# Sixteen of the 32 dots that the combine makes of fetched expert rows move to the expert part before it

## The edit

One constant is halved. `SOON`, `dots_by`, `rows_by`, `late_by` and `adds_by` follow from it: the expert part fetches 112 rows of u and makes 112 dots (46 in the first 80 tiles as before, 66 in place of 50 in the last 48), and the combine fetches 16 rows of u and makes 16 dots, one in each of the groups 1 to 16. The rows of v that the combine fetches and adds stay 128, spread over groups 1 to 31 by the new counts.

```diff
 DOTS_FROM, EARLY_DOTS = 22, 46
 DOT_COST = 1.25
 NSLOT = PH * TOPK
-LATE = 32
+LATE = 16
 SOON = NSLOT - LATE
 LATE_BY = 16
```

## The program it belongs to

```python
    def expert_chunk(args):
        xc, ic, gc = args
        act = jax.nn.gelu(jnp.einsum('cd,chkd->chk', xc, u_experts[ic]).astype(F32), approximate=False)
        wgt = (gc * act).astype(xc.dtype)
        return jnp.einsum('chk,chkd->cd', wgt, v_experts[ic])
...
    return x + gate2 * peer_ffn(h2, w_q, sub_keys, u_experts, v_experts)
```

## The kernel as it stood

| what | value |
|---|---|
| median of 3 runs | 1969.96 us (1963.08 to 1975.21) |
| the profiled execution's own time | 1967.47 us |
| its span in the profile | 1965.6 us |
| PE busy | 1860.4 us (95%) |
| PEld busy | 1628.9 us (83%) |
| DVE busy | 1532.8 us (78%) |
| POOL busy | 774.7 us (39%) |
| ACT busy | 723.2 us (37%) |
| moved by DMA | 526.24 MB, mean 268 GB/s |

### Its profile

One profiled execution on the slowest core, in us unless ns is written; L12 is line 12 of the kernel. 1 busy time (PEld: TensorE's weight loads), 2 busy tenths in 40 slices (PEclk: granted clock), 3 DMA queues, 4 the chain that ended last, 5 costly groups with the idle time before them and its releaser, 6 DMA issues. The chain is left out here.

```text
span 1965.6 us, 27970 instructions
## 1 busy us (share of the span) xinstructions
PE 1860.4 (95%) x10180; PEld 1628.9 (83%) x10180; DVE 1532.8 (78%) x2281; ACT 723.2 (37%) x969; POOL 774.7 (39%) x485
## 2 busy tenths in 40 slices
PE   5999979999899899989999999999989999999996
PEld 5888767777778888889999999999868888888885
DVE  7656367775447588999884599999778888888888
ACT  3322234444333322323333356655532333333331
POOL 0000096000041002557787677878443434333330
PEclk9999989999999999989999999999999999999998
DMA  8899277878482352669999989999999999999993
GB/s 303 281 312 331 89 211 225 250 222 268 155 283 65 69 106 50 154 178 244 275 248 267 265 243 304 302 325 317 334 391 390 391 390 391 390 391 389 391 392 126
DMA packets 305207, 526.24 MB, mean 268 GB/s; under 512 B 20282, under 2 KB 210283, under 8 KB 300524
## 3 DMA queue, kind: packets, MB, share of 16 engines
q1 hardware_dynamic: 268268, 391.10, 64.7%
q0 software_dynamic: 36864, 134.23, 19.7%
HBM read 438.75 MB, written 85.99 MB: 267 GB/s over the span
## 5 line engine op out<-in xcount | busy, mean ns | idle before, releaser
L123 PE MATMUL u_s<-h_hi,u_hi 128*128 128x384 f32 x1024 | 354.6, 346 | 23.8 <-POOL u_lo L1943 19.8
L125 PE MATMUL u_s<-h_hi,u_lo 128*128 128x384 f32 x1024 | 345.3, 337 | 0.0
L124 PE MATMUL u_s<-h_lo,u_hi 128*128 128x384 f32 x1024 | 345.1, 337 | 0.0
L123 PE MATMUL v_o<-v_v_hi,v_w_hi 128*128 128x512 f32 x768 | 301.8, 393 | 11.3 <-DVE v_w_lo L2197 6.7
L124 PE MATMUL v_o<-v_v_lo,v_w_hi 128*128 128x512 f32 x768 | 301.2, 392 | 0.0
L125 PE MATMUL v_o<-v_v_hi,v_w_lo 128*128 128x512 f32 x768 | 301.1, 392 | 0.0
L1943 POOL TENSOR_TENSOR u_lo<-u_ut,u_hi 128x1024 fp32r<-128x1024 f32 x79 | 196.8, 2492 | 100.9 <-ACT u_hi L1723 100.8
L123 PEld LDWEIGHTS u_s<-h_hi,u_hi 128*128 128x128 f32 x1024 | 194.0, 189 | 35.6 <-POOL u_lo L1943 22.3
L124 PEld LDWEIGHTS u_s<-h_lo,u_hi 128*128 128x128 f32 x1024 | 194.7, 190 | 0.0
L125 PEld LDWEIGHTS u_s<-h_hi,u_lo 128*128 128x128 f32 x1024 | 194.2, 190 | 0.0
L1395 POOL DMA_INDIRECT rows_buf<-in_u_experts_dram,few_idx x111 | 155.2, 1398 | 70.8 <-DMA v_gt<-expert_gates 48.7
(11 more groups left out here) (346 smaller groups left out, 4105.8 us busy)
## 6 DMA issues: line engine op xcount, KB each, us to landing
u_raw<-in_u_experts_dram SPq DMA_DIRECT2D x160, 256.0 KB
v_raw<-in_v_experts_dram SPq DMA_DIRECT2D x74, 512.0 KB
v_slot<-in_v_experts_dram SPq DMA_DIRECT2D x54, 512.0 KB
expert_acts<-u_ao SPq DMA_DIRECT2D x64, 384.0 KB
u_raw<-turned_experts SPq DMA_DIRECT2D x96, 256.0 KB
expert_gates<-u_gs SPq DMA_DIRECT2D x12, 2048.0 KB
v_gt<-expert_gates SPq DMA_DIRECT2D x30, 768.0 KB
w_in_raw<-in_w_in_dram SPq DMA_DIRECT2D x17, 1024.0 KB, 11.5
```

Source lines behind the costliest of these rows:

```text
L123: nc.tensor.matmul(out, w[0], x[0], start=first, stop=False)
L124: nc.tensor.matmul(out, w[0], x[1], start=False, stop=False)
L125: return nc.tensor.matmul(out, w[1], x[0], start=False, stop=last)
```

## A guess before measuring

The prediction took VectorE, nearly full beside TensorE, to bound the last 48 expert tiles and TensorE to bound the combine. It summed 1970 + 13 - 4 = 1979 us, range 1967 to 1991 us.

## Timing with the edit

Slower: a run takes 0.82% more time than it did.

| | before | changed |
|---|---|---|
| median of 7 runs each, us | 1967.7 (1963.08 to 1975.21) | 1983.64 (1978.71 to 1991.44) |
| ratio, 95% interval | | 1.0082 [1.0066, 1.0099] |
| span of the profiled execution, us | 1965.6 | 1976.8 |

The kernel became slower by 0.82%, about 16 us, which is clear of the noise. The profiled execution of the changed kernel is the fastest of its seven, so the two traces hold 11.2 us of the 16.

The account below looks back on a forecast made before the run.

Parts of the forecast that it names:

- both terms: Expert part loses 13 us from 16 more dots and fetches; combine, shedding them, gives back about 4 us.
- VectorE's work becomes 283.3 us, which no longer fits: Last 48 expert tiles: 16 more dots of 1.21 us add 19.4 us to VectorE, beyond the 276 us stretch.
- busy for only 216.9 of 276 us, so it should follow: Last 48 expert tiles: GpSimd has room to issue 16 more fetches; no time was added for them.
- +13 us for the expert part: Growth taken for the last 48 expert tiles, between 7.3 and 19.4 us, from VectorE's added dots.
- its two bounds, 7.3 and 19.4 us: Expert-part growth if all of VectorE's 12.1 us of idle time can be filled, or if none can.
- -4 us forecast: Combine: TensorE sets the pace, so the 19.4 us VectorE sheds returns only about 4 us.
- The strongest way to the other side, at 1956 us: Combine held by transfers at 391 GB/s gives back 21.5 us, expert part costs 7.3; no separate chance given.

## Afterwards

### Why the prediction was right in its time and wrong in its cause

The kernel took 1983.6 us, where 1979 us were forecast with a range of 1967 to 1991 us. As a change it was +16 us, from 1967.7 us, where +9 was forecast from 1970. The direction and the place of both terms held: the expert part, which now makes 16 more fetches and dots, lost, and the combine, which sheds them, gave a little back. The reason for the loss did not hold. The loss fell in the gated tiles, the last 48 tiles of the expert part, where the 16 fetches and dots went.

**The main cause.** The kernel became slower because 16 more fetches of 0.52 MB, 8.4 MB in all, went into the gated tiles, beside the loads of the expert tiles that TensorE's next product needs. The packets of that stretch already took 0.98 of the time of the 16 DMA engines. With the 16 fetches and dots left out of the expert part the kernel took 0.9969 of the time before; with the 16 fetches alone put back, and no dot made of them, it took 1.0068, nearly the 1.0082 of the change. With the bytes of such a fetch cut from 0.52 MB to 8 KB and the same kind of instruction issued, it took 0.9985; so the traffic is worth 1.0068 - 0.9985 = 0.83%, or 16 us. Plain loads of the same size in the same places cost 1.0051 - 0.9969 = 0.82%, the same. ScalarE's wait for the expert tiles says how: 18.8 us before, 39.6 us changed, 43.7 us with fetches alone, and 17.2 us with narrow fetches. It is passed on: ScalarE makes the high half of the tile, GpSimd from it the low half, and TensorE, which needs both, was idle for 17.0 us in the gated tiles where it had been idle for 5.2, and then ran in part at a lower granted clock (0.66 in 1210 to 1220 us, where it had been 1.00).

**The step that failed: "VectorE's work becomes 283.3 us, which no longer fits".** This step added 19.4 us of dots to VectorE's busy time of 263.9 us in 276 us, and took what did not fit as the loss. VectorE's busy time in the gated tiles of the changed kernel was 264.4 us in 292.4 us, not 283.3. With 16 dots added and no fetch, the kernel took 1962.6 us, ratio 0.9974 against 0.9969 without them: 0.05%, which the intervals cannot tell from nothing. The busy time had held waiting. The match tensor, one of the two that VectorE builds for each tile, took 1.22 us when GpSimd ran no subtraction and 2.29 us when it began under one. With the dots added and no fetch, the 48 matches took 92.4 us in place of 104.3, and the stretch did not grow; in the changed kernel the booked waiting of match and hot tensor fell by 19.0 us against 19.5 us of dots. The sign of it stood in the profile before: one and the same instruction between 1215 and 3340 ns long.

**The step that was missing: the fetches as transfers.** The prediction weighed the 16 fetches only as work of GpSimd, "busy for only 216.9 of 276 us, so it should follow". That part was nearly right: the issues alone (narrow fetches) cost 0.9985 - 0.9969 = 0.16%, about 3 us, inside the intervals. But the row of the gated tiles that the prediction quoted also said that the packets took 0.98 of the time of all 16 DMA engines in that stretch, at 299 GB/s. Beside the 391 GB/s of the combine, 299 may look like room. It was not: in 1160 to 1400 us the rate rose from 312 to 319 GB/s only, in which the queue of the fetches moved 5.8 MB more and that of the loads 4.0 MB less, and the stretch grew by 17.9 us. The Trainium skill has a rule for this in "DMA: Bandwidth & Descriptors", section "Issuing engines are not separate DMA queues": transfers started by different engines run on the same 16 DMA engines and interleave. These runs agree: with full fetches issued by GpSimd, ScalarE waited 43.7 us for tiles that SP had asked for, and with narrow ones 17.2 us.

**The size of the loss.** The forecast had +13 us for the expert part. The traces show 285.2 - 267.3 = 17.9 us from the first to the last copy of the gates, and by the ratios it is 1.0082 - 0.9969 = 1.1%, about 22 us. Step by step from the kernel without the 16 fetches and dots, the issue gives 0.16%, the bytes 0.83% and the dots 0.14% of it. The forecast came close only because its two bounds, 7.3 and 19.4 us, happened to lie about where the traffic put it.

**The combine: -4 us forecast, -6 us measured.** This term held in kind. The change in the combine alone gave 0.9969 [0.9954, 0.9983], 6 us. From the start of the last copy of the gates to the end of the kernel, it was 559.5 us before and 552.8 us after. Half of these 6.7 us lie at the very end: before, VectorE came late to it, with six fetched rows of v to add in the last group; now it has five, and waits for TensorE. The changed kernel's timeline shows the wait, in brackets:

```profile
1954.49 1.22 DVE L2254 TENSOR_TENSOR v_acc<-v_o,v_gate 128x1024 f32<-128x1024 f32 x1 [3.44 <-PE v_o L125]
```

From the start of TensorE's last matmul to the end of the kernel it was 15.3 us before and 11.9 us after. The rest, about 3 us, is in the combine ahead of that and was not isolated.

**The strongest way to the other side, at 1956 us, was rightly held unlikely.** It took the combine to be held by its transfers, at 391 GB/s. Then leaving out 8.4 MB should give 21.5 us, and it gave 6, though the DMA share had been 1.05 in 1500 to 1600 us. The waits of ScalarE in the combine turned over without moving the pace. Before, 1430 to 1970 us:

```profile
ACT v_v_hi L2148 <- PE v_o L125: 117.6, 29, 7.1
ACT v_v_hi L2148 <- DMA v_raw<-in_v_experts_dram: 115.0, 20, 16.4
...
ACT v_v_hi L2148 <- DMA v_slot<-in_v_experts_dram: 96.7, 13, 11.6
```

After:

```profile
ACT v_v_hi L2148 <- PE v_o L125: 256.0, 28, 11.0
...
ACT v_v_hi L2148 <- DMA v_raw<-in_v_experts_dram: 36.3, 8, 13.1
ACT v_v_hi L2148 <- DMA v_slot<-in_v_experts_dram: 36.2, 9, 10.9
```

ScalarE's waits for tiles of v to land fell from 211.7 to 72.5 us, and those for TensorE rose from 117.6 to 256.0 us; TensorE made 443 matmuls in 1500 to 1600 us before and 442 after.

**What stays open.** The effects of the dots (0.05% alone, 1.0082 - 1.0068 = 0.14% beside the fetches) and of the issue (0.16%) are smaller than the intervals. Whether the fetched rows delay the expert tiles by the bytes they take or by standing ahead of them in the engines' queues was not separated; both go away with the bytes. Why the engines show a share near 1 at 299 GB/s in the gated tiles and at 391 GB/s in the combine was not measured either.

### What to carry to other kernels

Work that is moved takes its transfers along, so they belong in the sum for the stretch it goes to. Neither GB/s nor DMA share gives their price by itself. The rate misleads: 299 GB/s in one stretch and 391 GB/s in the other went with a share near 1 in both. The share alone does not say that a stretch is held: 8.4 MB more cost 16 us in the gated tiles, at a share of 0.98, and 8.4 MB less gave back about 6 us in the combine, at 1.05. It took the run with the fetches alone to tell. Before busy time is added up, compare the shortest and the mean length of one instruction: what lies between them can be waiting, and here it took up 16 dots without a loss that could be measured.

### What the runs showed of the hardware that had not been expected

- Match tensors of 128x2048 bf16, with two SBUF inputs, that VectorE began under GpSimd's subtraction were booked as busy until 1.07 to 1.10 us after its end: 1.93 to 3.34 us, against 1.22 us for those that began without one. It went the other way too: the subtractions that began while VectorE built neither tensor took 2.37 to 2.59 us, and those that began under one up to 3.55 us. The dot with one operand in PSUM took 1.21 us under a subtraction.
- GpSimd spent no less time on issuing a fetch of 128 x 64 bytes (1650 ns in the mean) than on one of 128 x 4 KB (1443 ns in the kernel with the 16 full fetches), and 581 ns on a plain load of 0.52 MB.
- TensorE waited 3.4 us, and its granted clock was then 0.50 from 1212 to 1216 us: matmuls of 128x384 followed each other every 0.32 us, where they had every 0.17 us.
- Two more row buffers took away 22.8 us of waits for rows and gave no time back; the waits came up again as 24.0 us for TensorE.
